# Hybrid decoder block: transposes moved from TensorE to DMA, norm sums moved to GpSimd, score blocks that claim PSUM banks by pairs

## What was changed

It has five parts.

- The retention's keys are transposed by two DMA transposes per unit instead of eight TensorE transposes; the key decay moves into the scale of V's copy, and the decay of the scores into four VectorE instructions per unit.
- The attention results are transposed by one DMA each (32) instead of four TensorE transposes and a scaled copy from PSUM; the gain is applied while they are normalized.
- The norm ahead of the mixers squares on ScalarE in float32, adds up the squares on GpSimd (the last one on VectorE), and uses one ones-matmul per tile instead of eight. The other norms keep eight; that of the second feed-forward squares on ScalarE and VectorE and no longer on GpSimd.
- A score block's first matmul waits for its own bank and not for all four; the scheduler places the block when the four are due within 0.15 us and emits its matmuls together (`soon`, `held`).
- Four ET buffers instead of three, so exponentials may run one step further ahead.

The retention's output is also laid out by chunk in RT, its merge reads it in strides of four, and the weights `dk` are given back at other heads.

```diff
 def norm(xap, xb, t, gcol, done):
+    if done[0] != "mix":
+        ...
+            e = (("act", "dve") * 4 if done[0] == "f1" else ("act", "dve", "act", "act", "act", "act", "dve", "act"))[k]
+        ...
+    else:
+        yield acc_s.free
+        a = acc_s.get()
+        yield act(acc[a][:, :], xap(0), AF.Square, [xb(0)], [accb[a]], TT)
+        for k in range(1, KC):
+            yield sqf_s.free
+            i = sqf_s.get()
+            yield act(sqf[i][:, :], xap(k), AF.Square, [xb(k)], [sqfb[i]], TT)
+            if k < KC - 1:
+                yield tt(acc[a][:, :], acc[a][:, :], sqf[i][:, :], ALU.add, [accb[a], sqfb[i]], [accb[a]], TT,
+                         eng="pool")
+                sqf_s.put(i)
+        yield nsq_s.free
+        n = nsq_s.get()
+        yield tt(nsq[n][:, :], acc[a][:, :], sqf[i][:, :], ALU.add, [accb[a], sqfb[i]], [nsqb[n]], TT)
+        ...
+        yield mm(bk(m), ones1, nsq[n][:, :], True, True, [nsqb[n], b_cbf], [bkb[m]], TT, sig=True)
 ...
 def r_vev(b, pp, c, key):
-    yield act(vR[pp][:, c * TT:(c + 1) * TT], bk(b), AF.Copy, [bkb[b]], [vRb[pp][c]], TT)
+    w = PV_VDEC + key[1] * 4 + c
+    yield act(vR[pp][:, c * TT:(c + 1) * TT], bk(b), AF.Copy, [bkb[b], b_keep], [vRb[pp][c]], TT,
+              scale=keep[:, w:w + 1])
 ...
-def r_kt(u, h, t, pp):
-    for c2 in range(2):
-        yield r_tp.free
-        b = r_tp.get()
-        pb = bk(b).bitcast(BF16)
-        for i4 in range(4):
-            c, dc = c2 * 2 + i4 // 2, i4 % 2
-            yield tp(pb[:, i4 * 128:(i4 + 1) * 128], kr[pp][:, dc * TT + c * 128:dc * TT + (c + 1) * 128],
-                     [krb[pp]], [bkb[b]], i4 == 3)
-        for cc in range(2):
-            ...
-            yield ts(kT[pp][:, c * 256:(c + 1) * 256], pb[:, cc * 256:(cc + 1) * 256],
-                     pvec[:, PV_KDEC + h:PV_KDEC + h + 1], float(GAMMA[h] ** (-128.0 * (n - 7))), ALU.mult, ALU.mult,
-                     [bkb[b], b_const], [kTb[pp]], 256)
-        r_tp.put(b)
+def r_kt(pp):
+    for dc in range(2):
+        sl = slice(dc * TT, (dc + 1) * TT)
+        yield flip(kT[pp][:, sl].rearrange("p (c d) -> p c d", c=4), kr[pp][:, sl], [krb[pp]], [kTb[pp][dc]], 131072)
 ...
 def r_core():
-    yield tt(sD[pp][:, :].rearrange("p (c q) -> p c q", c=4), bk(b).rearrange("p (c q) -> p c q", c=4), dec,
-             ALU.mult, [bkb[b], b_cret], [sDb[pp]], TT)
+    for c in range(4):
+        sl = slice(c * 128, (c + 1) * 128)
+        yield stt(sD[pp][:, sl], bk(b)[:, sl], float(GAMMA[h] ** (128.0 * (t * 4 + c - 8))), keep[:, 0:128],
+                  ALU.mult, ALU.mult, [bkb[b], b_keep], [sDb[pp]], 190)
 ...
 def d_proj():
-    W.give(("dk", g))
     W.give(("dq", g))
+    if h in (5, 7):
+        W.give(("dk", h // 6))
 ...
 def d_score():
-    first = n == n0 and kk == 0 and m == 0
     ops.append(mm(o, dk[pp][pr, kt * 128:(kt + 1) * 128], dq[pp][pr, qt * 256 + q0:qt * 256 + 256],
                   kk == 0, True, [dkb[pp][kt // 4], dqb[pp][qt // 2]],
-                  bkb[0:4] if first else [bkb[2 * w + m]], (256 - q0) // 2,
+                  [bkb[2 * w + m]], (256 - q0) // 2,
                   sig=(kk == 1 and not diag), group=False, rows=64))
 ...
+    ops[0].soon = (Op("pe", None, [], bkb[0:4], 0.0), SLACK)
+    for op in ops[1:]:
+        op.held = True
 ...
-    w, e = n % 2, n % 3
-    yield lambda: pv_done[0] >= n - 2
+    w, e = n % 2, n % 4
+    yield lambda: pv_done[0] >= n - 3
 ...
 class Sched: def run(self):
-    key = (round(P.start(st[3]), 3), st[0], st[1])
+    op = st[3]
+    if op.held:
+        key = (0.0, st[0], st[1])
+    else:
+        s = P.start(op)
+        if op.soon is not None:
+            s = max(s, P.ready(op.soon[0]) - op.soon[1])
+        key = (round(s, 3), st[0], st[1])
 ...
 def d_tail(h, qt, q, tile):
     for i in range(4):
-        yield ts(dn[j][:, i * 128:(i + 1) * 128], r4[:, i, 0:128], s4[:, i:i + 1], None, ALU.mult, None,
-                 [rawb[i], sb_], [dnb[j]], 128, True)
+        yield stt(dn[j][:, i * 128:(i + 1) * 128], r4[:, i, 0:128], s4[:, i:i + 1], gdo[:, :], ALU.mult, ALU.mult,
+                  [rawb[i], sb_, b_gdo], [dnb[j]], 180)
     dO_s.put(tile)
-    yield d_main.free
-    b = d_main.get()
-    pb = bk(b).bitcast(BF16)
-    for i in range(4):
-        yield tp(pb[:, i * 128:(i + 1) * 128], dn[j][:, i * 128:(i + 1) * 128], [dnb[j]], [bkb[b]], i == 3)
+    o3 = DIF[:, (t * 8 + h) * TT:(t * 8 + h + 1) * TT].rearrange("p (a b) -> p a b", a=4)
+    yield flip(o3, dn[j][:, :], [dnb[j]], [DIFb[t * 8 + h]], 131072)
     dn_s.put(j)
-    yield ts(DIF[:, (t * 8 + h) * TT:(t * 8 + h + 1) * TT], pb[:, 0:512], gdo[:, 0:1], None, ALU.mult, None,
-             [bkb[b], b_gdo], [DIFb[t * 8 + h]], TT)
-    d_main.put(b)
```

More of the change, by code:

```diff
@@ L24 @@
 NCORES = 8
+SLACK = 0.15
 LAM_INIT = 0.8 - 0.6 * math.exp(0.0)
@@ L36 @@
 PV_GDQ, PV_GDK, PV_GMQ, PV_GMK, PV_INV = 32, 33, 34, 36, 38
-PV_KDEC, PV_F2, PV_LNF = 40, 44, 48
-CB_ID, CB_O1024, CB_BD64, CB_O256, CB_ONE, CB_TRI, CB_N = 0, 128, 256, 384, 512, 640, 768
+PV_F2, PV_LNF, PV_VDEC = 40, 44, 128
+CB_ID, CB_BD64, CB_ONE, CB_TRI, CB_N = 0, 128, 256, 384, 512
 ENG_NAMES = ("pe", "act", "dve", "pool", "sp")
@@ L58 @@
 class Op:
-    __slots__ = ("eng", "fn", "reads", "writes", "cost", "lat", "sig", "fuse", "tab", "dma", "rows")
+    __slots__ = ("eng", "fn", "reads", "writes", "cost", "lat", "sig", "fuse", "tab", "dma", "rows", "soon", "held")
     def __init__(self, eng, fn, reads, writes, cost, lat=0.0, signal=True, fuse=True, tab=None, dma=None, rows=128):
         self.rows = rows
+        self.soon, self.held = None, False
         self.eng, self.fn, self.reads, self.writes = eng, fn, reads, writes
@@ L393, in build_program @@
         lamv_d = din("lamv", [1, 384])
-        cret_d = din("cret", [128, 512])
+        keep_d = din("keep", [128, 192])
         cbf_d = din("cbf", [128, CB_N], BF16)
@@ L450, in build_program @@
         cbf = fixed("cbf_sb", CB_N, BF16)
-        cret = fixed("cret_sb", 512, F32)
-        gdo = fixed("gdo_sb", 1, F32)
+        gdo = fixed("gdo_sb", 128, F32)
         epsc = fixed("epsc", 1, F32)
@@ L469, in build_program @@
         b_eps = Buf("eps")
-        b_cret = Buf("cret")
         b_lam = Buf("lam")
@@ L496, in build_program @@
         with Lay(XB) as L:
-            RT, RTb = L.one("RT", NT * 16 * TT, BF16, NT * 4)
+            RT, RTb = L.one("RT", NT * 16 * TT, BF16, NT * 16)
         with Lay(XB) as L:
@@ L515, in build_program @@
             for i in range(2):
-                for lst, bl, nm, n, dt in ((qr, qrb, "qr", 1024, BF16), (kr, krb, "kr", 1024, BF16),
-                                           (kT, kTb, "kT", 1024, BF16), (sgt, sgtb, "sgt", 512, F32)):
-                    t_, b_ = L.one(f"{nm}{i}", n, dt)
+                for lst, bl, nm, n, dt, parts in ((qr, qrb, "qr", 1024, BF16, 1), (kr, krb, "kr", 1024, BF16, 1),
+                                                  (kT, kTb, "kT", 1024, BF16, 2), (sgt, sgtb, "sgt", 512, F32, 1)):
+                    t_, b_ = L.one(f"{nm}{i}", n, dt, parts)
                     lst.append(t_)
@@ L531, in build_program @@
             uu, uub = L.many("uu", 20, TT, BF16)
+            acc, accb = L.many("acc", 2, TT, F32)
+            sqf, sqfb = L.many("sqf", 2, TT, F32)
         with Lay(SB) as L:
@@ L547, in build_program @@
             sD, sDb = L.many("sD", 2, TT, BF16)
+            keep, b_keep = L.one("keep_sb", 192, F32)
         with Lay(SB) as L:
@@ L567, in build_program @@
             dn, dnb = L.many("dn", 2, TT, BF16)
-            ET, ETb = L.many("ET", 3, 1024, BF16)
+            ET, ETb = L.many("ET", 4, 1024, BF16)
             dU, dUb = [], []
@@ L588, in build_program @@
         identb = cbf[:, CB_ID:CB_ID + 128]
-        ones_d = cbf[:, CB_O1024:CB_O1024 + 128]
         bd64 = cbf[:, CB_BD64:CB_BD64 + 128]
-        ones256 = cbf[:, CB_O256:CB_O256 + 128]
         ones1 = cbf[:, CB_ONE:CB_ONE + 128]
@@ L688, in build_program @@
         ms_pool = pool_of(7)
+        acc_s, sqf_s = Slots(range(2)), Slots(range(2))
         def norm(xap, xb, t, gcol, done):
-            yield ms_pool.free
-            m = ms_pool.get()
-            for k in range(KC):
-                yield nsq_s.free
[L695 to L702, removed]
+            if done[0] != "mix":
+                yield ms_pool.free
+                m = ms_pool.get()
+                for k in range(KC):
+                    yield nsq_s.free
+                    i = nsq_s.get()
+                    e = (("act", "dve") * 4 if done[0] == "f1" else ("act", "dve", "act", "act", "act", "act", "dve", "act"))[k]
+                    if e == "act":
+                        yield act(nsq[i][:, :], xap(k), AF.Square, [xb(k)], [nsqb[i]], TT)
+                    else:
+                        yield tt(nsq[i][:, :], xap(k), xap(k), ALU.mult, [xb(k)], [nsqb[i]], TT)
+                    yield mm(bk(m), ones1, nsq[i][:, :], k == 0, k == KC - 1, [nsqb[i], b_cbf], [bkb[m]], TT, sig=True)
```

(99 more changed lines are left out.)

## The computation

```python
x = x + 0.5 * swiglu_ffn(rms_norm(x, g_ffn1), w_ffn1_in, w_ffn1_out)   # x: (8, 2048, 1024) float32
h = rms_norm(x, g_mix)
rq, rk, rv, rg, dq, dk, dv, mq, gates = split(h @ w_in)                # 13312 columns
# A: retention, 4 heads (q, k 256 wide, v 512), chunks of 128
def step(state, qkv):
    scores = einsum('bhid,bhjd->bhij', qc, kc) * intra_decay           # gamma^(i-j), i >= j
    out = scores @ vc + (qc * q_decay) @ state
    state = chunk_decay * state + (kc * k_decay).T @ vc
ret = rms_norm(ret) * silu(rg)
# B: causal differential attention, 8 heads, two softmax maps of width 64
a = softmax(s0) - lam * softmax(s1);  dif = rms_norm(a @ v, g_diff_out) * (1 - lam_init)
# C: cross-attention into 256 memory tokens, 4 heads -> mo
y = sigmoid(g0) * (ret @ w_br_ret) + sigmoid(g1) * (dif @ w_br_diff) + sigmoid(g2) * (mo @ w_br_mem)
x = x + y @ w_o
x = x + 0.5 * swiglu_ffn(rms_norm(x, g_ffn2), w_ffn2_in, w_ffn2_out)
```

## The kernel as it stood

| what | value |
|---|---|
| median of 3 runs | 2416.55 us (2415.44 to 2417.32) |
| the profiled execution: its time, its span | 2416.2 us, 2415.1 us |
| TensorE matmul busy | 2345.1 us, 97% |
| VectorE / ScalarE / GpSimd busy | 1248.6 / 962.3 / 140.7 us |
| TensorE on the chain that ended last | 91% |
| granted TensorE clock, share of full | 0.995 to 0.996 on all cores |

### Its profile

How to read it: one execution, slowest core, us unless ns; L and a number is a source line. 1 busy time by engine, 2 the same in 40 slices (tenths; PEclk the granted TensorE clock), 3 DMA queues, 4 the chain that set the end, 5 groups by cost and what they waited for, 6 DMA issues and landing times.

```text
span 2415.1 us, 34622 instructions; the slowest of 8 cores (2411.1 to 2415.1 us)
## 1 busy us (share of the span) xinstructions
PE 2345.1 (97%) x13568; PEld 1131.1 (47%) x13568; DVE 1248.6 (52%) x2411; ACT 962.3 (40%) x1647; POOL 140.7 (6%) x173
## 2 busy tenths in 40 slices
PE   6999999999999999999999999999999999999998
PEld 2444444444444444454444465565554444444443
DVE  5577334485555562112444576777754655344334
ACT  3111110247766764134631487788861121101110
POOL 1000000110000000000000111111100110000000
PEclk9999999999999999999999999999999999999999
DMA  8231321342332414242012200200205322211203
GB/s 233 39 58 24 52 41 30 100 110 37 63 56 39 73 25 79 49 74 53 18 18 44 45 2 2 48 7 2 36 2 139 70 44 35 53 35 19 52 18 139
DMA packets 52109, 124.56 MB, mean 52 GB/s; under 512 B 36976, under 2 KB 37232, under 8 KB 40688
## 3 DMA queue, kind: packets, MB, share of 16 engines
q0 software_dynamic: 10512, 75.50, 18.2%
q1 hardware_dynamic: 41440, 46.84, 6.7%
HBM read 172.66 MB, written 16.78 MB: 78 GB/s over the span
## 4 chain that ended last, share of the span: by engine, by line
PE 91%; ACT 3%; DVE 3%; DMA 1%; issue 1%; SPq 0%; DVEq 0%; ACTq 0%; POOLq 0%
PE pw L597 91%; ACT ET L608 2%; DMA wbuf<-w_in 1%; PE pw L601 1%; ACT nrs L608 1%; DMA xT<-x 0%; DVE dU L612 0%; DVE qraw L631 0%; DVE drc L612 0%; DVE dn L612 0%; DVE dU L631 0%; ACT L608 0%; DVE hT L612 0%; DVE mqn L612 0%; ACT nsq L608 0%
## 5 line engine op out<-in xcount | busy, mean ns | idle before, releaser
L597 PE MATMUL pw<-hT,wbuf 128*128 128x512 bf16 x4864 | 1170.3, 381 | 13.2 <-DVE hT L612 4.4
L597 PEld LDWEIGHTS pw<-hT,wbuf 128*128 128x128 bf16 x4864 | 470.9, 98 | 549.0 <-issue 30.0
L608 ACT ACTIVATE sgf<-pw 128x512 f32<-128x512 f32 x176 | 104.2, 596 | 703.7 <-PE pw L597 703.7
L597 PE MATMUL pw<-uu,wbuf 128*128 128x512 bf16 x1408 | 334.4, 379 | 0.0
L597 PE MATMUL pw<-wbuf,hT 128*128 128x512 bf16 x1280 | 305.7, 379 | 1.1 <-DMA wbuf<-w_in 1.1
L608 ACT ACTIVATE ET<-pw 128x1024 bf16<-128x1024 f32 (+1 forms) x288 | 265.8, 973 | 64.3 <-PE pw L597 62.7
L620 DVE TENSOR_TENSOR uu<-pw,sgf 128x512 bf16<-128x512 f32 x176 | 120.9, 690 | 277.6 <-PE pw L597 277.3
L597 PEld LDWEIGHTS pw<-uu,wbuf 128*128 128x128 bf16 x1408 | 137.8, 98 | 165.9
L597 PEld LDWEIGHTS pw<-wbuf,hT 128*128 128x128 bf16 x1280 | 122.6, 98 | 136.0 <-issue 3.6
L597 PE MATMUL pw<-Vd,ET 128*128 128x129 bf16 x2176 | 174.1, 220 | 7.4 <-ACT ET L608 4.2
L612 DVE SCALAR_TENSOR_TENSOR xT<-pw,xT 128x512 f32<-128x512 f32 x192 | 130.7, 689 | 75.7 <-PE pw L597 71.9
(11 more groups left out here) (125 smaller groups left out, 2197.6 us busy)
## 6 DMA issues: line engine op xcount, KB each, us to landing
wbuf<-w_in POOLq DMA_DIRECT2D x26, 1024.0 KB, 10.6
wbuf<-w_ffn_in POOLq DMA_DIRECT2D x21, 1024.0 KB, 10.1
wbuf<-w_ffn_out POOLq DMA_DIRECT2D x10, 1024.0 KB, 9.5
xs<-xT SPq DMA_DIRECT2D x4, 2048.0 KB, 14.2
xT<-x SPq DMA_DIRECT2D x6, 1024.0 KB, 23.5
wbuf<-w_br_ret POOLq DMA_DIRECT2D x4, 1024.0 KB, 10.0
wbuf<-w_mem_kv POOLq DMA_DIRECT2D x4, 1024.0 KB, 11.1
x2l<-xs SPq DMA_DIRECT2D x2, 2048.0 KB, 15.1
```

The costliest lines, as they stand in the source:

```text
L597: return Op("pe", lambda e: e.matmul(out, lhsT=lhsT, rhs=rhs, start=start, stop=stop, **kw), reads, writes, n / 2400.0 + 0.003, 0.17, sign ...
L608: return Op("act", lambda e: e.activation(out=out, in_=in_, func=func, **kw), reads, writes, c, 0.08, fuse=("accum_out" not in kw), tab=TA ...
```

## Timing with the edit

Faster: a run takes 1.1% less time than it did.

The changed kernel takes 2390.06 us (2388.88 to 2391.47, 3 runs) against 2416.55 us; the ratio is 0.9890 with a 95% interval of 0.9876 to 0.9904, so 26.6 us less (23.2 to 30.0). Some executions of these kernels show a lower granted clock on the cores of one die and take longer; they are left out of every ratio here. The profiled execution took 2388.88 us, its span is 2387.8 us, and its cores lie between 2382.2 and 2387.8 us.

A forecast was written before the change was run, and what follows sets the result against it. The prediction took TensorE to bound the kernel nearly everywhere. Gains of 6 (norm), 10 (key transposes), 11 (result transposes) and 6 us (claims, buffer, copies) made 33, less 3 given back: 2416.5 - 30, about 2386 us, range 2368 to 2402.

The forecast's parts named there:

- the sum: Whole kernel: gains of 6, 10, 11 and 6 us make 33 us, less 3 us given back, so 2416.5 - 30.
- One matmul's price: TensorE: 0.216 us per matmul at the first feed-forward's pace; 128 key transposes counted at 10 us, 128 result transposes at 11.
- The norm, counted at 6 us: Mixers' norm: 28 ones-matmuls, seven of eight in each of four tiles, leave TensorE at 0.216 us each, 6 us gained.
- The key transposes, counted at 10 us: Retention: 128 TensorE transposes of keys occupied 12.6 us, some of it pipeline overlap, so 10 us gained.
- The result transposes, counted at 11 us: Differential attention: 128 TensorE transposes of results occupied 13.1 us, some of it pipeline overlap, so 11 us gained.
- is needed only in the later merge: Differential attention: a result's DMA transpose, about 2.4 us from issue to landing, is not needed before the later merge.
- The single-bank claims and the fourth buffer, counted at 6 us: Attention stage: about half of TensorE's 5.8 and 4.2 us waits recovered, and VectorE loses its PSUM copies, 6 us gained.
- What was given back, counted at 3 us: Serial GpSimd adds lengthen the norm at the retention's entry and shorter units hide weight loads less, 3 us lost.
- The feared other side: Retention: 64 queued transposes delay state updates 2.4 us in 16 units, losing 38 us, about 2424 us; slower by over 0.2%: 0.04.

## Review

### Why the prediction was right, and where its parts were off

The forecast was 2386 us (2368 to 2402) and the kernel takes 2390.06 us. The main cause is the one it named: TensorE bounds the kernel nearly everywhere, and 284 of its matmuls (28 of a norm, 256 transposes of 128x128) left it. Between the two profiles TensorE's busy time falls from 2345.1 to 2321.8 us, by 23.3 us, of a span that falls by 27.3 us; its idle time falls by only 4.0 us. The removed matmuls' own time is about 20 us of this (28 at 0.216 us, the pace of the dense first feed-forward, and 256 at 0.056 us, worked out below).

That the sum came so near is in part luck. It put 27 us on the removed matmuls, where about 20 came from them, and 6 - 3 = 3 us on everything else, where about 7 came (4.0 us of idle time, and 3 us of busy time that the same matmuls no longer take). The two misses offset each other.

- **One matmul's price.** The sum took 0.216 us for a 128x512 matmul and about 0.08 us for a transpose (10 and 11 us for 128 each). In the attention stage, where transposes were all that TensorE lost, its busy time fell by 6.95 us with 124 of them gone, which is 0.056 us each. So the transposes by themselves were worth some 7 us a set of 128, not 10 or 11; where a set gained more, other things went with them.
- **The norm, counted at 6 us.** Alone in the kernel before it made 9.4 us (6.0 to 12.6). The matmuls give 6.0 us by their issue time. On the profiled core the exit of the retention gave more, where TensorE's idle 3.0 us and a granted clock of 0.98 over 220 us became 0 and 1.00; the entry cost about 1 us. The trace suggests that this is a matter of the order that the build-time scheduler finds; no run tested it.
- **The key transposes, counted at 10 us.** Alone they made 8.9 us (5.8 to 12.1). About 7 us is issue time. On the profiled core the retention's merge ended 13.3 us earlier, with the granted clock at its exit at 1.00 instead of 0.98, which suggests that this exit had a part in the gain too; the interval is too wide to say how much.
- **The result transposes, counted at 11 us.** With the weights given back later they made 10.6 us (7.5 to 13.5) alone, some 7 us of it issue time. Without that release they lost 4.1 us. The forecast saw the danger only for the retention's state updates, and said that a result "is needed only in the later merge". That step was wrong: the transpose also holds one of two tiles that the next result is written to. When three 1 MB weight loads started within 14 us, one transpose took 31.6 us instead of 2.4, VectorE waited 14.6 us for the tile, and that core ended 15.6 us behind one whose VectorE waited only 0.3 us. Over the eight cores of that execution, VectorE's wait for a transpose went from 0.2 to 14.9 us and the end from 2402.4 to 2418.0 us. The line of the diff that gives `dk` back at other heads, which the forecast passed over, repairs this when the transposes are moved alone. In the whole change its worth is unclear: with the old release the ratio to the kernel before was 0.9913 (0.9898 to 0.9929), with the new one 0.9890 (0.9876 to 0.9904), while a single core stood 5 to 8 us behind the next in three of four executions with the old release.
- **The single-bank claims and the fourth buffer, counted at 6 us.** Alone they made 6.0 us (3.6 to 8.5): TensorE's waits for exponentials in the attention stage fell from 10.0 to 2.9 us, and those for the norms of q and k (`nrs`) rose from 2.3 to 6.0 us.
- **What was given back, counted at 3 us.** This term, for the longer norm at the retention's entry and for weight loads with less time to hide, was probably too small. The four parts alone add up to 9.4 + 8.9 + 10.6 + 6.0 = 34.9 us, close to the forecast's 33; together they make 26.6 us (23.2 to 30.0). About 8 us is lost between them, an estimate that the five intervals, taken as independent, leave open by some 7 us to either side. The profiles point to where. Up to the last matmul of the retention's merge the profiled cores gained 8.4 us with the norm alone and 13.3 with the key transposes alone, but 14.9 with all parts: 6.8 us of these two are lost there. Each alone had the exit's granted clock back from 0.98 to 1.00, and by this reading that gain, counted in both, can be had only once; with all parts the clock is 0.99, and TensorE idles 4.6 us there, where with the norm alone it idled for none. How far such a stretch moves by order alone is seen from the two parts that leave the matmuls before the attention stage as they were: with the result transposes alone (and the later release) it was 1.3 us shorter, with the claims and the buffer alone 3.5. In the attention stage the parts meet the same limits: TensorE's waits for `nrs` and for the copies of finished outputs are 8.0 and 4.5 us against 2.3 and 1.2, and from its first score to the next merge's first matmul the stage took 428.9 us before, 419.5 with the result transposes alone (and the later release), 423.4 with the claims and the buffer alone, and 418.0 with all parts: 9.4 and 5.5 us alone, 10.9 together, so 4.0 us are lost here. The remaining edits (the layout of the retention's output with its merge, and the second feed-forward's squares off GpSimd) were not run by themselves.

The exit's loss has a visible chain. The memory attention's first load (`memT`) waits in SyncE's queue behind the last transposes of the retention's output, and ScalarE waits for it. In order of time, from the chain of the changed kernel:

```profile
926.31 1.19 SPq L647
...
927.59 1.22 SPq L647
...
928.86 7.99 DMA memT<-mem
```

ScalarE's wait for that tile is 9.7 us, against 0.8 us in the kernel before, where the load stood behind such transposes too but landed in 5.5 us and not in 8.0:

```profile
  DMA memT<-mem: 9.7, 1
```

TensorE itself waited 3.2 us for the squares behind it. At the entry of the retention the six GpSimd adds of each norm tile form the chain that ended last:

```profile
488.11 1.29 POOL acc L628
...
489.54 1.28 POOL acc L628
...
490.95 1.28 POOL acc L628
```

TensorE's idle time there is 6.7 us against 4.4, and of it 2.2 us against 0.4 are waits for the norm's sum and for its result. These two seams were read from the traces and not tested by a run; how much of the 6.8 us each holds stays open.

The feared other side, 2.4 us of DMA latency in each of 16 retention units, did not come: in the changed kernel TensorE waited 0.3 us in all for a transposed key.

### What to carry to other kernels

Where TensorE is busy for 97% of the span, price a removed matmul by its issue time (the pace of a dense stretch, not the shown length of one), and then look for what the freed time runs into next: here some 8 of the 35 us that the parts made alone were missing when they were together. A transfer that replaces engine work brings a queue with it: ask for every tile that it reads who wants to write it next, and count enough tiles, or place bulk loads elsewhere, for its worst landing time and not for its median. When a schedule is made at build time, a part's measured worth includes the order that it happens to produce, so measure parts alone and together before adding them up.

### What the runs showed of the hardware

- A DMA transpose that lands in 2.4 us in a quiet time took 10 to 18 us at worst on the cores where the 1 MB loads were spread, and 17 to 32 us where three started within 14 us. In the 40 us of the collision (1535 to 1575 us on the core that ended last) the transposing queue moved 0.33 MB in 1370 packets (0.24 KB each), the weights' queue 3.15 MB in 432 (7.3 KB each). The Trainium skill (DMA: Bandwidth & Descriptors, section Queues, rings and completion order) says that each DMA engine takes turns between queues packet by packet. No run here measured such turns, nor whether the packets that the profile counts are the packets of that rule; if they are, equal turns would favour the loads.
- The core that waited 14.6 us ended 15.6 us behind the first one, although TensorE stood still for only 7.8 and 4.1 us: after each stop the granted clock was lower. Stretches of the core that ended last when the result transposes were moved alone: start and end, length, busy us (instructions) of TensorE's matmuls, its weight loads, VectorE, ScalarE and GpSimd, then the granted clock, DMA share and GB/s:

```profile
1555.00:1560.00 5.00, 0.00 (x0) 0.00 (x0) 0.73 (x3) 0.00 (x0) 0.18 (x1) 0.83 1.00 148
1560.00:1565.00 5.00, 2.69 (x17) 1.58 (x18) 0.00 (x0) 1.94 (x2) 0.00 (x0) 0.50 1.00 117
...
1570.00:1575.00 5.00, 0.94 (x5) 0.28 (x3) 4.39 (x15) 0.86 (x3) 1.04 (x1) 0.70 0.17 35
1575.00:1580.00 5.00, 5.00 (x37) 2.81 (x36) 2.51 (x6) 4.08 (x6) 0.00 (x1) 0.62 0.13 26
1580.00:1585.00 5.00, 4.94 (x58) 2.99 (x56) 2.11 (x2) 4.10 (x6) 2.05 (x2) 1.00 0.01 3
```

TensorE stood still from 1555 to 1560 us and came back at 0.50, the lower of its two levels (1.2 of 2.4 GHz); after the second wait it worked 5 us at 0.62 with 37 matmuls, where the next 5 us at 1.00 held 58.
